# Attention sinks as a 257th score column, value products one slot later, and the roots for the next x ahead of a weight cast

## What was changed

The sink is written as a 257th column beside the 256 masked scores of each head, so the row maximum and the sum of the exponentials hold it already; its own minimum, addition, exponential and the addition to the sum go. The products with the values, and the copies of their results, come one slot later (n+5 and n+6), and the units begin one slot earlier so that the last still ends in time. In tiles 0 and 1 GpSimd takes the roots of the next tile's first two x blocks, and issues the loads of its third and fourth, behind cast 29 of the tile's 38 weight slabs, instead of behind cast 31.

```diff
--- before.py
+++ after.py
@@ -96,7 +96,7 @@
         s += [("ga", g, c) for c in range(4)] + [("gp", g, c) for c in range(4)]
 
 
-    third, fourth, end = (s.index(x) - 5 for x in (("gp", 0, 3), ("gp", 1, 3), ("ga", 3, 0)))
+    third, fourth, end = (s.index(x) - 6 for x in (("gp", 0, 3), ("gp", 1, 3), ("ga", 3, 0)))
     begin = (0, third // 2, third, fourth, end + 1)
     unit = {}
     for g in range(4):
@@ -157,9 +157,10 @@
     mixT = at("mixT", 47.5, [128, 16, 512], BF16)
     khT = at("khT", 47.5, [128, 4, 16, 128], BF16)
 
-    P = [at(f"P{i}", (63.5, 65.5, 128)[i], [128, 4, 256], BF16) for i in range(3)]
-    PT = at("PT", 67.5, [128, 2, 2, 512], BF16)
-    sS = at("sS", 72, [128, 2, 1024], F32)
+    P = [at(f"P{i}", (63.5, 65.5 + 1 / 32, 128)[i], [128, 4, 258], BF16) for i in range(3)]
+    PT = at("PT", 67.5 + 1 / 16, [128, 2, 2, 512], BF16)
+
+    sS = at("sS", 72 - 1 / 32, [128, 2, 4, 257], F32)
     attn = at("attn", 80, [128, 2, 4, 512], F32)
     ckb = at("ckb", 80, [128, 16, 256], BF16)
     pooledT = at("pooledT", 96, [128, 8, 512], BF16)
@@ -197,10 +198,10 @@
 
     gpre, gpsc, gmpre, gpsch = col(16), col(16), col(16), col(16)
     gvec3 = small[:, 0:48]
-    sk, nsk = col(64), col(64)
+    sk = col(64)
     msx, rx = col(4), col(4)
     fsq, fsum, rf = col(16), col(8), col(4)
-    negm, nm, skb, esk, rsum, rden = col(8), col(8), col(8), col(8), col(8), col(8)
+    negm, rsum, rden = col(8), col(8), col(8)
     ssq2, ms2, r2 = col(36), col(9), col(9)
     epsc, mhalf = col(1), col(1)
     assert o <= 448
@@ -226,7 +227,7 @@
     hT_act, hT_dve, kT_rdy, v_rdy, q_rdy, u_rdy = [S(n) for n in ("hT_act", "hT_dve", "kT_rdy", "v_rdy", "q_rdy", "u_rdy")]
     kh_act, kh_dve, pl_act, pl_dve, carry_rdy = [S(n) for n in ("kh_act", "kh_dve", "pl_act", "pl_dve", "carry_rdy")]
     s_full, t_full, v_full = S("s_full"), S("t_full"), S("v_full")
-    s_read, skb_rdy, p_exp, p_rdy = [S(n) for n in ("s_read", "skb_rdy", "p_exp", "p_rdy")]
+    s_read, max_rdy, p_exp, p_rdy = [S(n) for n in ("s_read", "max_rdy", "p_exp", "p_rdy")]
     pt_rdy, av_rdy, ta_rdy, g_used, mix_rdy, f_rdy = [S(n) for n in ("pt_rdy", "av_rdy", "ta_rdy", "g_used", "mix_rdy",
                                                                    "f_rdy")]
     v_self, p_self, kv_staged, u_staged = S("v_self"), S("p_self"), S("kv_staged"), S("u_staged")
@@ -536,14 +537,15 @@
             gp.wait_ge(p_self, n_self)
             gp.tensor_tensor(out=rf[:, i:i + 1], in0=fsum[:, 4:5], in1=mhalf, op=ALU.pow).then_inc(rf_rdy, 1)
 
-        def prepare(k):
+        def prepare(k, blocks):
             nb = TILES[k][1]
-            for i in range(nb):
+            for i in blocks:
                 rms_of(x_use["prep", k, i])
                 if i + 2 < nb:
                     load_x("prep", k, i + 2)
-            for i in range(3):
-                load_x("res", k - 1, i)
+            if nb - 1 in blocks:
+                for i in range(3):
+                    load_x("res", k - 1, i)
 
         def post(k):
             gb0, nb = TILES[k]
@@ -590,15 +592,17 @@
             if m % NBLK == 8:
                 load_x("prep", m // NBLK + 1, 0)
                 load_x("prep", m // NBLK + 1, 1)
+            if m % NBLK == 29:
+                prepare(m // NBLK + 1, range(2))
             if m % NBLK == 31:
-                prepare(m // NBLK + 1)
+                prepare(m // NBLK + 1, range(2, TILES[m // NBLK + 1][1]))
             if m % NBLK == NBLK - 1:
                 post(m // NBLK)
         for k in range(2, len(TILES)):
             if k < 4:
                 load_x("prep", k + 1, 0)
                 load_x("prep", k + 1, 1)
-                prepare(k + 1)
+                prepare(k + 1, range(TILES[k + 1][1]))
             else:
                 for i in range(3):
                     load_x("res", k, i)
@@ -863,8 +867,8 @@
                             pe.wait_ge(wpool_in, 16)
                         group(b, banks[b][:, 0:T], lambda kc: wpool_sb[:, g, kc, c * 128:(c + 1) * 128],
                               lambda kc: pooledT[:, 2 * g + kc, 0:T], 2)
-                if n - 4 in unit:
-                    pv(k, *unit[n - 4])
+                if n - 5 in unit:
+                    pv(k, *unit[n - 5])
                 if n - 3 in unit:
                     p_transposes()
                 if n in unit:
@@ -1048,15 +1052,14 @@
 
             nonlocal n_exp
             r = n_exp % 2
-            ac.wait_ge(skb_rdy, n_exp + 1)
+            ac.wait_ge(max_rdy, n_exp + 1)
             if n_exp >= 3:
                 ac.wait_ge(t_full, n_exp - 2)
             if k:
                 ac.wait_ge(h2_out[0], 16 * ((m0(k) + 1) // 2))
-            ac.activation(out=esk[:, 4 * r:4 * r + 4], in_=skb[:, 4 * r:4 * r + 4], func=AF.Exp)
             for h in range(4):
-                m = ac.activation(out=P[n_exp % 3][:, h, :], in_=sS[:, r, h * 256:(h + 1) * 256], func=AF.Exp,
-                                  bias=nm[:, 4 * r + h:4 * r + h + 1], accum_out=rsum[:, 4 * r + h:4 * r + h + 1])
+                m = ac.activation(out=P[n_exp % 3][:, h, 0:257], in_=sS[:, r, h, :], func=AF.Exp,
+                                  bias=negm[:, 4 * r + h:4 * r + h + 1], accum_out=rsum[:, 4 * r + h:4 * r + h + 1])
             m.then_inc(p_exp, 1)
             n_exp += 1
 
@@ -1096,8 +1099,8 @@
                     p_evac()
                 if n:
                     gemm_evac(k, *slots[n - 1])
-                if n - 5 in unit and unit[n - 5][2] == 1:
-                    av_evac(k, *unit[n - 5][0:2])
+                if n - 6 in unit and unit[n - 6][2] == 1:
+                    av_evac(k, *unit[n - 6][0:2])
                 if n - 1 in unit:
                     exps(k)
                 a = n - (len(slots) - 8)
@@ -1229,18 +1232,15 @@
             mask = C_MSAM if k == 0 and i == 0 else (C_MASK + 512 if k == 0 and i == 1 else C_MASK)
             ve.wait_ge(s_full, n_max + 1)
             c0 = (32 if k == 0 and i == 0 else 0) + (2 * g + e) * 4
+            ve.tensor_copy(out=sS[:, r, :, 256], in_=sk[:, c0:c0 + 4])
             for half in range(2):
                 m1 = mask + 512 * half if mask == C_MSAM else mask
-                m = ve.tensor_tensor(out=sS[:, r, half * 512:(half + 1) * 512], in0=banks[S0 + half][:],
-                                     in1=cstb[:, m1:m1 + 512], op=ALU.add)
+                m = ve.tensor_tensor(out=sS[:, r, 2 * half:2 * half + 2, 0:256],
+                                     in0=banks[S0 + half][:].rearrange("p (h k) -> p h k", h=2),
+                                     in1=cstb[:, m1:m1 + 512].rearrange("p (h k) -> p h k", h=2), op=ALU.add)
             m.then_inc(s_read, 1)
             ve.wait_ge(s_read, n_max + 1)
-            ve.tensor_reduce(out=negm[:, r4], in_=sS[:, r, :].rearrange("p (h k) -> p h k", h=4), axis=AX.X, op=ALU.max,
-                             negate=True).then_inc(v_self, 1)
-            own()
-            ve.tensor_tensor(out=nm[:, r4], in0=negm[:, r4], in1=nsk[:, c0:c0 + 4], op=ALU.min).then_inc(v_self, 1)
-            own()
-            ve.tensor_tensor(out=skb[:, r4], in0=nm[:, r4], in1=sk[:, c0:c0 + 4], op=ALU.add).then_inc(skb_rdy, 1)
+            ve.tensor_reduce(out=negm[:, r4], in_=sS[:, r, :, :], axis=AX.X, op=ALU.max, negate=True).then_inc(max_rdy, 1)
             n_max += 1
 
         def normalize():
@@ -1249,12 +1249,10 @@
             r = n_unit % 2
             r4 = slice(4 * r, 4 * r + 4)
             ve.wait_ge(p_exp, n_unit + 1)
-            ve.tensor_tensor(out=rden[:, r4], in0=rsum[:, r4], in1=esk[:, r4], op=ALU.add).then_inc(v_self, 1)
-            own()
-            ve.reciprocal(out=rden[:, r4], in_=rden[:, r4]).then_inc(v_self, 1)
+            ve.reciprocal(out=rden[:, r4], in_=rsum[:, r4]).then_inc(v_self, 1)
             own()
             for h in range(4):
-                m = ve.tensor_scalar(out=P[n_unit % 3][:, h, :], in0=P[n_unit % 3][:, h, :], scalar1=rden[:, 4 * r + h:4 * r + h + 1],
+                m = ve.tensor_scalar(out=P[n_unit % 3][:, h, 0:256], in0=P[n_unit % 3][:, h, 0:256], scalar1=rden[:, 4 * r + h:4 * r + h + 1],
                                      scalar2=None, op0=ALU.mult)
             m.then_inc(p_rdy, 1)
             n_unit += 1
@@ -1347,7 +1345,6 @@
 
         ve.wait_ge(c_sp, 32)
         ve.wait_ge(c_pool, 16)
-        ve.tensor_scalar(out=nsk, in0=sk, scalar1=-1.0, scalar2=None, op0=ALU.mult)
         ve.tensor_scalar(out=gpsch, in0=gpsc, scalar1=0.5, scalar2=None, op0=ALU.mult).then_inc(v_self, 1)
         own()
         for i in range(4):
```

## The computation

```python
def sink_softmax(s, mask, sinks):
    s = jnp.where(mask, s, NEG_INF)
    sk = sinks.astype(jnp.float32)[:, :, None]
    m = jnp.maximum(jnp.max(s, axis=-1), sk)
    p = jnp.exp(s - m[..., None])
    denom = jnp.sum(p, axis=-1) + jnp.exp(sk - m)
    return p / denom[..., None]

def decoder_layer(x, ...):
    h = rmsnorm(x, norm_attn_pre)
    q, k, v, u, ga, gp = split_proj(h, w_in)          # 2048 -> 7680
    a, k_state, v_state = attn_fn(q, k, v)            # 32 heads of 64, 4 kv heads
    p, u_state = pool_branch(u_hist, u, pos0, w_pool, pool_scale)
    mixed = jax.nn.sigmoid(ga) * a + jax.nn.sigmoid(gp) * p
    x = x + rmsnorm(jnp.einsum('btd,de->bte', mixed, w_out), norm_attn_post)
    h2 = rmsnorm(x, norm_mlp_pre)
    f = jnp.einsum('btf,fd->btd', jnp.square(jax.nn.relu(
            jnp.einsum('btd,df->btf', h2, w_up))), w_down)
    return x + rmsnorm(f, norm_mlp_post), k_state, v_state, u_state
```

## Where the time went without the edit

| | |
|---|---|
| time, median of 3 runs | 3734.72 us (3733.33 to 3742.53) |
| profiled execution, slowest core | 3737.34 us, span 3736.1 us |
| granted clock, mean of that core | 0.96 |
| TensorE busy | 3355.8 us, 90% |
| VectorE, ScalarE, GpSimd busy | 1569.3, 972.5, 274.8 us |
| L1058, the exponentials (ScalarE), x544 | 267.5 us, 493 ns each |
| L1238, the row maximum (VectorE), x136 | 165.9 us, 1220 ns each |
| L1056 (ScalarE, 128x4), x136 | 27.9 us, 205 ns each |
| L1241, L1243, L1252 (VectorE, 128x4), x136 each | 22.2 us, 163 ns each |
| L812, products with the values (TensorE), x512 | 54.0 us, 289 ns each |

### Profiler output for the unedited kernel

How to read it: one execution, slowest core, us unless ns; L and a number is a source line. 1 busy time by engine, 2 the same in 40 slices (tenths; PEclk the granted TensorE clock), 3 DMA queues, 4 the chain that set the end, 5 groups by cost and what they waited for, 6 DMA issues and landing times.

```text
span 3736.1 us, 52847 instructions; the slowest of 8 cores (3700.2 to 3736.1 us)
## 1 busy us (share of the span) xinstructions
PE 3355.8 (90%) x18984; PEld 1684.6 (45%) x18984; DVE 1569.3 (42%) x2944; ACT 972.5 (26%) x2516; POOL 274.8 (7%) x394
## 2 busy tenths in 40 slices
PE   4789788888898899788799999999998999999996
PEld 2344344334454454454455555555543444444442
DVE  1375256624664664563332233223354422223336
ACT  2365246523553553541101000100031000000002
POOL 1000120012001001000100000000000000000000
PEclk9899899899999999999899999999999999999998
DMA  9978885888346337336744444444468844545565
GB/s 202 167 135 168 181 240 143 185 201 255 126 177 237 131 152 252 135 135 168 130 68 68 68 68 68 68 68 68 68 126 179 146 74 74 79 68 78 81 124 147
DMA packets 244426, 495.98 MB, mean 133 GB/s; under 512 B 9326, under 2 KB 201326, under 8 KB 215036
## 3 DMA queue, kind: packets, MB, share of 16 engines
q0 software_dynamic: 204224, 253.72, 41.3%
q1 hardware_dynamic: 39948, 238.89, 18.8%
HBM read 602.56 MB, written 89.91 MB: 185 GB/s over the span
## 4 chain that ended last, share of the span: by engine, by line
PE 67%; DMA 16%; DVE 8%; ACT 5%; issue 4%; POOL 1%; DVEq 0%; ACTq 0%; SPq 0%; POOLq 0%
PE bank L649 40%; PE bank L933 24%; DMA wsl<-w_in 6%; DMA wsl<-wscr 3%; ACT P L1058 2%; DMA wsl<-w_out 2%; DMA wsl<-w_up 2%; DVE sS L1234 2%; DVE small L1238 2%; DMA xr<-xp 1%; PE bank L786 1%; PE bank L812 1%; ACT PT L1068 1%; PE bank L772 1%; DVE f L1212 1%
## 5 line engine op out<-in xcount | busy, mean ns | idle before, releaser
L649 PE MATMUL bank<-wsl,upT 128*128 128x512 bf16 x4352 | 949.4, 380 | 9.2 <-DMA wsl<-w_down 5.5
L649 PE MATMUL bank<-hT,wsl 128*128 128x384 bf16 (+1 forms) x4000 | 816.9, 362 | 94.5 <-DMA wsl<-w_in 42.7
L649 PEld LDWEIGHTS bank<-wsl,upT 128*128 128x128 bf16 x4352 | 426.0, 98 | 522.6 <-issue 17.2
L649 PEld LDWEIGHTS bank<-hT,wsl 128*128 128x128 bf16 x4000 | 390.6, 101 | 472.0 <-issue 181.4
L1159 ACT ACTIVATE ta<-bank 128x384 f32<-128x384 f32 (+1 forms) x320 | 156.8, 531 | 1532.1 <-PE bank L933 1508.7
L933 PE MATMUL bank<-h2Ta,wsl 128*128 128x384 bf16 x3072 | 504.2, 328 | 23.4 <-DMA wsl<-w_up 21.1
L1409 DVE TENSOR_TENSOR acc<-bank,acc 128x512 f32<-128x512 f32 x476 | 327.3, 691 | 446.4 <-PE bank L649 446.4
L1382 DVE TENSOR_TENSOR upT<-ta 128x384 bf16<-128x384 f32 (+1 forms) x320 | 185.2, 609 | 743.6 <-ACT ta L1159 743.6
L933 PE MATMUL bank<-h2Tb,wsl 128*128 128x512 bf16 x2048 | 445.1, 380 | 17.2 <-DMA wsl<-w_up 17.2
L933 PEld LDWEIGHTS bank<-h2Ta,wsl 128*128 128x128 bf16 x3072 | 301.6, 98 | 225.5 <-issue 27.9
L933 PEld LDWEIGHTS bank<-h2Tb,wsl 128*128 128x128 bf16 x2048 | 200.8, 98 | 260.4 <-issue 20.0
(11 more groups left out here) (121 smaller groups left out, 1961.1 us busy)
## 6 DMA issues: line engine op xcount, KB each, us to landing
wsl<-wscr SPq DMA_DIRECT2D x136, 1024.0 KB, 7.0
wsl<-w_up POOLq DMA_DIRECT2D x64, 1024.0 KB, 10.3
wsl<-w_down POOLq DMA_DIRECT2D x64, 1024.0 KB, 12.3
wsl<-w_in POOLq DMA_DIRECT2D x42, 1024.0 KB, 16.4
wscr<-wsl SPq DMA_DIRECT2D x38, 1024.0 KB, 9.3
xr<-xp POOLq DMA_DIRECT2D x29, 1024.0 KB, 12.9
x1s<-f POOLq DMA_DIRECT2D x17, 1024.0 KB, 10.3
yp<-acc SPq DMA_DIRECT2D x32, 512.0 KB, 5.9
```

What stands on the lines that cost most here:

```text
L649: m = pe.matmul(out, lhsT=lhs_of(kc), rhs=rhs_of(kc), start=(kc == 0), stop=(kc == kcn - 1))
```

## On the chip

New time over old: 0.9752, so faster.

The changed kernel is faster: the ratio to the kernel before is 0.9752, with a 95% interval of 0.973 to 0.9774. On the 3734.72 us of before that is 3734.72 x 0.9752 = 3642 us, or 93 us less. Some executions of either kernel are slower, with a lower granted clock on one die, and are left out of all times and ratios here. The profiled execution of the changed kernel took 3657.86 us, the longest of the four that remain (3644.22, 3644.33, 3646.81 and 3657.86 us), so the traces account for less than the times: the slowest core's span goes from 3736.1 to 3656.8 us, 79.3 us.

A forecast was written before the change was run, and what follows sets the result against it. The prediction took TensorE (90% busy) to set the kernel, with attention waits and, in tiles 0 and 1, weight casts pacing it. Terms of 52, 3 and 20 us sum to 75 us: 3735 - 75 = 3660 us, range 3625 to 3700 us.

The forecast's parts named there:

- Products with the values one slot later: Attention, tiles 2 to 4: about 3.5 us more slack; with the sink column, about 52 us of TensorE's waits back.
- The sink as a column: Attention units: small operations go, taking roughly 1 us out of each chain from scores to probabilities; counted within the 52 us.
- The sum for tiles 2 to 4: Tiles 2 to 4: about 52 us of attention waits back, and 3 us for fewer slots at the lower clock.
- The clock: TensorE: fewer gaps may also spare some slots at the lower clock, counted as 3 us.
- The roots ahead of the waiting cast: Tiles 0 and 1: x loaded some 15 us sooner in each tile, giving 20 of the 30 us of tanh waits.
- What the forecast put at nothing: Tiles 0 and 1: weight casts set the pace, so a DMA wait takes back most of what TensorE's own waits cost.
- The way to a slower time: Tiles 0 and 1: x loads delay w_in or w_out by 17 us, attention waits only move; about 3765 us, chance 0.02.

## Looking back

### Why the prediction was right, and where its steps missed

**The main cause.** The measured gain is 93 us (ratio 0.9752, 3642 us against 3735 us). The traces account for some 80 us of it. Most, 55.8 us on the mean core, falls in tiles 2 to 4, where TensorE is the engine that should set the time and stood waiting for the attention units' chain through VectorE and ScalarE. The sink column shortened that chain and gave 32.1 us alone; the later products gave it one slot of slack and gave 24.6 us alone; both together gave 56.1 us. Of the 55.8 us, 44.0 us are waits of TensorE (112.6 to 68.6 us) and 11.6 us its busy time (752.4 to 740.8 us). GpSimd's earlier roots gave 13 to 21 us in tiles 0 and 1, by the measure. The range of 3625 to 3700 us around 3660 us held.

**Products with the values one slot later.** The prediction expected the extra slot to cover single waits of at most 4.0 us, so that most of the 50.2 us that the products waited for ScalarE's copy of the probabilities, and half of 15.1 us for their bank, would come back. With the slot alone the wait of 50.2 us did go to nothing, but tiles 2 to 4 gained only 24.6 us: some 30 us of waits came up instead, for the tanh (13.5), for the pooled copy (10.8) and for the scaled probabilities (7.7, of which 2.2 before). This is the step that failed. ScalarE works through one list: it stood for the row maximum (3.67 us in one unit of the trace before, with the copy of the probabilities and the tanh behind it), and the slot moves the consumer of that copy, not ScalarE. Here the 50.2 us were what the removal of the wait could give at most, and the next waits were close behind. Whether the units' earlier begin, which belongs to the same edit, brought some of them about stays open.

**The sink as a column.** The prediction put the saving at roughly 1 us in each unit's chain. The traces have, from the end of the row maximum to the first exponential, 992.76 - 991.91 = 0.85 us before and 983.04 - 982.83 = 0.21 us after, and 0.26 us less ahead of the reciprocal, against 0.07 us for the copy that comes first: 0.8 us. That mechanism was right, but it was counted only as help for the same 50 us. It is worth 32.1 us alone, more than the slot, and it adds to the slot (56.1 us together against 56.7 us as a sum). That fits a chain that comes earlier as a whole, with everything behind the exponentials in ScalarE's list, but the link is argued and not measured. With three idle 128x4 operations put back where the sink's had stood, tiles 2 to 4 took 32.0 us more; with the same three behind the signals to ScalarE and TensorE, 6.7 us more. So about four fifths of it is the latency ahead of the signal, and about one fifth the work.

**The sum for tiles 2 to 4.** The forecast was 52 us of waits and 3 us for the clock, 55 us; measured were 44.0 us of waits and 11.6 us of TensorE's busy time, 55.8 us on the mean core. That the sum came out was luck: one term was 8 us too large and the other 8.6 us too small. The slot, too, was counted on for more than it gave and the sink column for less.

**The clock.** The forecast allowed 3 us for fewer slots at the lower clock. On the profiled cores the granted clock rises from 0.960 to 0.966 over the execution. In stretches of 10 us of tiles 2 to 4 it is below 0.95 in 22 of 88 before and in 13 of 82 after (18 of 85 with the slot alone, 14 of 84 with the sink column alone, each on a core 3). One of these of the kernel before: TensorE did nothing from 890 to 892 us, at 1.00, was granted 0.50 from 894 to 896 us, and 1.00 again from 898 us. The matmuls of the slots between which the units stand (128x384, with hT) went from 339 to 333 ns each on these cores, those of w_out kept 379 ns. TensorE's busy time over all cores fell by 11.6 us with the same records, by 1.4 us with the slot alone and by 9.1 us with the sink column alone. So the term was too small by some 8.6 us, if the fall of the busy time is put down to the clock. Why the slot, which took as much off the waits as the sink column (23.3 and 23.5 us), left the busy time nearly as it was, no run shows.

**The roots ahead of the waiting cast.** The forecast took 20 us of the 30.3 us that TensorE waited for the tanh in tiles 0 and 1, because the DMA queues are nearly full there. Measured over the cores, GpSimd's casts 31 and 33 moved 34 us closer together in the two tiles, and some 14.5 us of that went back into the neighbouring casts: 19.5 us net. The ratios say 14 us for the roots alone (interval 1 to 27 us), and 21 us as the gap between the kernels with and without them, of which one is known to 22 us either way. The start of tile 2 comes 13.1 and 14.4 us earlier in the same two comparisons. So 20 us lies within the measures, at their upper end. The reason was right: the load of x had stood behind two casts, ScalarE's square behind that load, and the tanh behind the square. The Trainium skill ("Trainium Architecture — The Big Picture", section "Inside one NeuronCore") states that each engine has its own instruction stream and that they synchronize only through semaphores; this trace agrees, as a 16.33 us load on GpSimd's queue stopped TensorE only by way of ScalarE's list.

**What the forecast put at nothing.** In tiles 0 and 1 it gave the slot and the sink column no gain, as a DMA wait would take back what TensorE's own waits gave. With these two together and the roots left where they were, the mean core reached tile 2 after 869.5 us, against 880.4 us: some 11 us, though the cores scatter by more than that. With the terms for tiles 2 to 4 nearly met and the roots' at most met, this is a part of why the time came out below 3660 us.

**The way to a slower time.** It was that the loads of x would hold the casts back by 17 us a tile. Between casts 29 and 31 the distance grew by 2.4 us in tile 0 and not at all in tile 1, and in the trace of tile 1 GpSimd takes the roots in a gap in which it waits for TensorE anyway (8.06 us are left of that wait).

**What stays open.** The timed ratio says 93 us and the profiled executions 79.3 us on the slowest core. The profiled execution of the changed kernel was 13.6 us longer than the shortest one of the same kernel, and no trace shows where.

### What to carry to other kernels

When two engines pass small results to and fro inside in-order lists, look at what stands between the producer's last useful operation and its signal: three operations of 0.16 us cost 32.0 us in 72 units ahead of the signal, and 6.7 us behind it. Giving the consumer more slack removed the wait that the profile names, but gave back only about half of it (24.6 of 50.2 us), because other waits on the same producers came up; count such a term with a discount. Read TensorE's busy time beside its waits, as here a fifth of the gain in these tiles stood there. An issuing engine should do what others wait for before it waits for the next slab, above all where the load that this sets off would otherwise queue behind two casts.

### What the runs showed of the hardware that was not expected

A wait of VectorE for its own 128x4 operation is not free when the next operation is independent. Two runs show it that differ only in two such waits a unit, behind idle operations that were put into the changed kernel. From the start of the second of these operations to the start of the next, independent one it took 0.41 us with the wait (985.59 to 986.00 us) and 0.18 us without (988.17 to 988.35 us). The two waits cost 831.8 - 818.2 = 13.6 us in the 72 units of tiles 2 to 4, twice the 6.7 us that the three operations themselves cost there.

The Trainium skill ("VectorE: DVE Perf Modes", section "The DRAIN you can't avoid") reports that eight copies with a semaphore after each took 13.88 us, as long as eight with one at the end, so that the semaphore cost nothing extra. By that figure one copy took about 1.7 us (an estimate from the page's 13.88 us). The operations here take 0.16 us and signal in both runs; only the wait was taken away. For a wait behind an operation this short the measured 0.23 us decides.
